# The end of the last expert layer: down(21) before gate(22), two pairs of PSUM banks for the down products, and the combine steps moved on VectorE

## The chip, the cores and the metric

The kernel runs on one core of a Trainium2 chip. The time is device microseconds (us) for one execution of the whole program. Before the change it took 2637.27 us (median of 3 runs, 2632.49 to 2637.51). One further execution was profiled; it took 2634.51 us and its trace spans 2632.6 us.

## What is computed

Two transformer layers over 1024 tokens of width 1024 (layer 0 carries 256 context tokens too). Each layer has a mixer (retention and neighbourhood attention in layer 0, windowed attention in layer 1) and then a mixture of 32 experts, of which each token takes two. The change lies in the experts of layer 1 and in the final norm behind them:

```python
def grouped_expert_mlp(h, expert, weight, w_gu, w_down):
    ...
    def expert_block(args):
        idx, e = args
        gate, up = jnp.split(h_pad[idx] @ w_gu[e], 2, axis=-1)   # 1024 -> 2 x 512
        return (jax.nn.silu(gate) * up) @ w_down[e]              # 512 -> 1024
    y = lax.map(expert_block, (slot_tok.reshape(n_blocks, MOE_BLOCK), block_e))
    y = y.reshape(-1, d) * slot_w[:, None]
    return jnp.zeros((n + 1, d), y.dtype).at[slot_tok].add(y)[:n]

def reference(...):
    for layer in range(DEPTH):
        ...                                       # x = x + g1 * mixer(...)
        x = x + g2 * hierarchical_moe(hx, *moe_w).reshape(x.shape)   # layer 1
    return rms_norm(x, final_g)
```

All data is float32.

## The kernel before

The experts are sorted by how many tokens they got. Layer 1 works in 23 blocks of 128 rows (0 to 22): 14 hold one expert each and 9 hold two experts with 64 rows each (a pair block). Block 21 is a pair, block 22 is the last single expert; block 20 is single.

**One block.** GpSimd (POOL) gathers the rows of block b from the DRAM tensor `h2d`, and VectorE (DVE) transposes them (`rows_in`, line 2940). TensorE (PE) multiplies them in two halves, named `gate(b)` and `up(b)` after the pieces of weights that they use: each half adds four of the eight 128-deep slices to both the gate and the up output (PSUM banks 2 and 3). Then ScalarE (ACT) takes silu of bank 2 (line 2875), DVE multiplies (`mul`, line 2949), and DVE transposes the product into `guT` (`gu_in`, 16 instructions of line 2963). PE makes the down product from it (`down(b)`, banks 5 and 6). DVE scales it by the gate row and evicts it (`result`, line 2981), and POOL scatters it into the DRAM tensor `yd` (`scatter`, line 3058). All three products are line 2734 in the profile. For the last block alone the product is transposed by PE instead (`turn_gu`, line 2744, into bank 4) and copied by DVE (line 2955).

**Order.** The order is written out per engine. PE runs gate(b), up(b), down(b-1) for each b; at the end it runs gate(22), down(21), up(22), turn_gu(22), down(22). DVE runs rows_in(b+1), mul(b), gu_in(b), result(b-1).

**Weights.** Each expert has three pieces of 2 MB (`g`, `u`, `d`); a pair block needs two of each. Six buffers hold them. The class `Moe` lists the pieces in the order of their use and gives each the buffer that comes free first; SyncE (SP) issues the loads in that order, each once its buffer's last reader on PE has finished. It is one queue, so a load that waits holds up those behind it. In layer 1 the last loads are (with what frees the buffer): d20 (down 19), g22 (down 19), d21 and d21' (gate 21, both), u22 (up 21), d22 (up 21).

**The end.** When all scatters but the last have landed (`y_landed`, SP), SP loads from `yd` the two expert rows of each token, eight tiles of 2 x 512 KB, two tiles in flight at most (line 3165). Tiles 0, 1, 4 and 6 are added on DVE (`combine`, lines 3228 and 3229), tiles 2, 3, 5 and 7 on PE with diagonal matrices (`final_pe`, lines 3246 and 3248), which comes behind down(22) in PE's order. ACT sums the squares of each tile and takes the root (lines 3289, 3294), DVE scales it (`fin`, lines 3260 and 3261) and POOL writes it to the output (line 3207). The rows of block 22 don't take the way through `yd`: POOL gathers their other terms (`fix_rows`), DVE adds the result of down(22) straight from `yb` (lines 3268, 2981, 3271, 3277), and POOL writes these rows (line 3213).

Of the kernel before, what the change touches and what calls it, by code (L numbers as in the profile page):

```python
# [18 lines left out]
ALU = mybir.AluOpType  # L19
# [129 lines left out]
def program(nc, A, out):  # L149
    with ExitStack() as ctx:  # L150
# [17 lines left out]
        PS = ctx.enter_context(nc.psum_tensor("PS", [P, 8, 512], F32))  # L168
# [177 lines left out]
        class Moe:  # L346


            def __init__(self, l):
                self.l, self.n = l, f"m{l}"  # L350
                self.blocks, self.pieces, self.at, self.fills = moe_blocks(l), [], {}, [0] * 6
                nb, known = len(self.blocks), {}
                for b in range(nb + 1):
                    for part, k in (("g", b), ("d", b - 1), ("u", b)) if l == 1 and b == nb - 1 else (("g", b), ("u", b), ("d", b - 1)):
                        if not 0 <= k < nb:
                            continue
                        for r, lo, hi in self.blocks[k]["parts"]:
                            if (part, r) not in known:
                                known[part, r] = len(self.pieces)
                                self.pieces.append(dict(part=part, rank=r))  # L360
                            i = known[part, r]
                            self.pieces[i]["last"] = k
                            self.at.setdefault((part, k), []).append((i, lo, hi))
                held = [None] * 6

                def free_at(q):
                    if held[q] is None:
                        return -1
                    x = self.pieces[held[q]]
                    return dict(g=4 * x["last"], u=4 * x["last"] + 1, d=4 * x["last"] + 6)[x["part"]]  # L370
                for i, x in enumerate(self.pieces):
                    q = min(range(6), key=lambda q: (free_at(q), q))
                    self.fills[q] += 1
                    x.update(buf=q, fill=self.fills[q], freed=held[q])
                    held[q] = i
                assert len(self.pieces) == 3 * EXP
# [2375 lines left out]
                                       half == 0 and k == 0, half == 1 and k == 3)  # L2752
            return mm

        def down_product(s, ws):
            for c in range(2):
                for k in range(4):
                    mm = block_product(PS[:, 5 + c, :], guT[s][:, k, :], ws, k, slice(c * 512, c * 512 + 512), k == 0, k == 3)
            return mm

        down_out = PS[:, 5:7, :].rearrange("p b n -> p (b n)")

        def overflow_count(eng, l):
            eng.wait_ge(*done(f"r{l}_ctl", 1))
# [15 lines left out]
        def moe_pe(pe, l):  # L2780
            moe, n = Moe(l), f"m{l}"
            nb = len(moe.blocks)

            def turn(b):
                pe.wait_ge(*done(f"{n}_hb{b % 2}", hb_in(b)))
                if b >= 1:
                    pe.wait_ge(*done(f"{n}_hbT", b))
                rows_turned(b % 2).then_inc(S(f"{n}_tr"), 1)

            def gate(b):  # L2790
                pe.wait_ge(*done(f"{n}_hbT", b + 1))
                if l == 0 and b == 0:
                    pe.wait_ge(*done("ada_ev", EARLY + 1))
                if b >= 1:
                    pe.wait_ge(*done(f"{n}_mul", b))
                half_product(b % 2, 0, moe.weights(pe, "g", b)).then_inc(S(f"{n}_ga"), 1)

            def up(b):
                half_product(b % 2, 1, moe.weights(pe, "u", b)).then_inc(S(f"{n}_gu"), 1)

            def turn_gu(b):
                pe.wait_ge(*done(f"{n}_mul", b + 1))
                gated_turned(b % 2).then_inc(S(f"{n}_gt"), 1)

            def down(b):
                pe.wait_ge(*done(f"{n}_guT", b + 1))
                if l == 0 and b == 0:
                    pe.wait_ge(*done("ada_ev", EARLY + 2))
                if b >= 1:
                    pe.wait_ge(*done(f"{n}_y", b))  # L2810
                down_product(b % 2, moe.weights(pe, "d", b)).then_inc(S(f"{n}_dn"), 1)

            if l == 0:
                ada_mid_product(pe, 1, range(KC))
            else:
                running(6)
            turn(0)
            running(1, bank=3)
            for b in range(nb - l):
                gate(b)  # L2820
                if b == 0:
                    route_shift(pe, l)
                if b == 0:
                    turn(1)
                up(b)
                if b == 0:
                    route_fold(pe, l)
                if b >= 1:
                    down(b - 1)
            if l == 1:  # L2830
                gate(nb - 1)
                down(nb - 2)
                up(nb - 1)
            turn_gu(nb - 1)
            down(nb - 1)
            count = overflow_count(pe, l)
            if l == 0:
                running(6)
                ada_late_product(pe)

            o = f"v{l}"

            def first():
                pe.wait_ge(*done(f"{o}_dve", 1))
                pe.wait_ge(*done(f"{n}_y", nb))
                nt = tiles_of(l)
                for j in range(2):
                    for t in range(nt):
                        mm = nc.tensor.matmul(PS[:, 4, 0:2 * OVF], ovp[j][:, t, :], ovr[j][:, t, :],
                                              start=(j == 0 and t == 0), stop=(j == 1 and t == nt - 1))  # L2850
                mm.then_inc(S(f"{o}_pe"), 1)

            def block(b):
                pe.wait_ge(*done(f"{o}_hb", 16 * b + 16))
                rows_turned(0).then_inc(S(f"{o}_pe"), 1)
                pe.wait_ge(*done(f"{o}_dve", 3 * b + 3))
                pe.wait_ge(*done(f"{o}_w", 48 * b + 48))
                half_product(0, 0, [(R(piece_at[0], 4096).rearrange("p (k n) -> p k n", k=4), 0, P)])
                half_product(0, 1, [(R(piece_at[1], 4096).rearrange("p (k n) -> p k n", k=4), 0, P)]).then_inc(S(f"{o}_pe"), 1)
                pe.wait_ge(*done(f"{o}_dve", 3 * b + 4))  # L2860
                gated_turned(0).then_inc(S(f"{o}_pe"), 1)
                pe.wait_ge(*done(f"{o}_dve", 3 * b + 5))
                down_product(0, [(R(piece_at[2], 4096).rearrange("p (k n) -> p k n", k=4), 0, P)]).then_inc(S(f"{o}_pe"), 1)
            if l == 1:
                return lambda: overflow(pe, l, block, first, count=count)
            overflow(pe, l, block, first, count=count)
# [65 lines left out]
        def moe_dve(dve, l):  # L2932
# [16 lines left out]
                V.tensor_tensor(gub[b % 2], PS[:, 3, :], sg[b % 2], ALU.mult).then_inc(S(f"{n}_mul"), 1)  # L2949

            def gu_in(b):
                if b == nb - 1:
                    dve.wait_ge(*done(f"{n}_gt", 1))
                    dve.wait_ge(*done(f"{n}_dn", b - 1))
                    V.tensor_copy(guT[b % 2].rearrange("p k n -> p (k n)"), PS[:, 4, :]).then_inc(S(f"{n}_guT"), 1)
                    return
# [9 lines left out]
            def result(b):  # L2966
# [11 lines left out]
                dve.wait_ge(*done(f"{n}_dn", b + 1))  # L2978
                if b >= 2:
                    dve.wait_ge(*done(f"{n}_yo{b % 2}", 16 * (b // 2)))  # L2980
                V.tensor_tensor(yb[b % 2], down_out, row, ALU.mult).then_inc(S(f"{n}_y"), 1)  # L2981

            route_first(dve, l)
            rows_in(0)
# [9 lines left out]
            for b in range(1, nb - l):  # L2994
# [3 lines left out]
                if b < nb - 1:  # L2998
                    gu_in(b)
                result(b - 1)  # L3000
            if l == 1:
                result(nb - 2)
                mul(nb - 1)
            gu_in(nb - 1)
            if l == 0:
                result(nb - 1)
            o = f"v{l}"

            def block(b):
# [10 lines left out]
                    dve.wait_ge(*done(f"{o}_sel", b + 1))  # L3020
                    row = gsel
                dve.wait_ge(*done(f"{o}_pe", 4 * b + 5))
                V.tensor_tensor(yb[0], down_out, row, ALU.mult).then_inc(S(f"{o}_y"), 1)

            def first():
                for q in range(2):
# [2 lines left out]
                    dve.wait_ge(*done("ada_mm", ADA))  # L3029
                overflow_places(dve, l)  # L3030
            if l == 1:
                return lambda: result(nb - 1), lambda: overflow(dve, l, block, first, lambda count: again_dve(dve))
            overflow(dve, l, block, first)

        def moe_pool(pool, l):
# [212 lines left out]
                        mm = nc.tensor.matmul(o, wdiag[:, i, j, :], yg[1][t % len(yg[1])][j][:, c], start=False, stop=(j == 1))  # L3248
                mm.then_inc(S("c1_pe"), 1)

        def final_dve(dve, result):
            ch = chain(dve)
            V = nc.vector
            combine = cmb_tile(dve, 1)
# [1 line left out]
            def fin(t):  # L3256
# [5 lines left out]
                                       op0=ALU.mult, op1=ALU.mult).then_inc(S("fin"), 1)  # L3262
            combine(0)
            combine(1)
            dve.wait_ge(*done("fg_in", 16))
            fin(0)
            dve.wait_ge(*done("fx_in", 48))
            ch(V.scalar_tensor_tensor(out=fx_a, in0=fx_b, scalar=wrow[:, 1:2], in1=fx_a, op0=ALU.mult, op1=ALU.add))
            result()
            dve.wait_ge(*done("m1_y", n_blk[1]))  # L3270
            V.scalar_tensor_tensor(out=fx_a, in0=yb[(n_blk[1] - 1) % 2], scalar=wrow[:, 0:1], in1=fx_a, op0=ALU.mult, op1=ALU.add)\
                .then_inc(S("fx_z"), 1)
            fin(1)
            combine(ON_DVE[2])
            dve.wait_ge(*done("fx_rt", 1))
            ch(V.reciprocal(fxr, fxr))
            V.scalar_tensor_tensor(out=fx_a, in0=fx_a, scalar=fxr, in1=fgrow, op0=ALU.mult, op1=ALU.mult).then_inc(S("fx_done"), 1)
            fin(2)
            combine(ON_DVE[3])
            for t in range(3, XT):  # L3280
                fin(t)

# [206 lines left out]
        def _(dve):  # L3489
# [23 lines left out]
            if STAGE < 8:  # L3513
                return
            out_dve(dve, 1)
            result, rest = moe_dve(dve, 1)
            final_dve(dve, result)
            rest()

        @block.gpsimd  # L3520
# [54 lines left out]
```

## Time and profile before

| what | value |
|---|---|
| median of 3 runs | 2637.27 us (2632.49 to 2637.51) |
| the profiled execution | 2634.51 us, span 2632.6 us |
| PE busy | 2505.9 us (95%) |
| DVE busy | 1501.1 us (57%) |
| line 2734 (all expert products) | 1020.6 us busy, 55.4 us idle before it, 41.9 of these for the gate and up weights |
| DMA, mean over the span | 224 GB/s; above 400 GB/s in most slices of the expert stages |

The page says that PE is busy nearly throughout, and that in the expert stages the DMA engines are too: the stretch that the change touches has both at their limit until the last weights are in flight. The shares over the span say nothing on the last 80 us; those have to be read from the timeline and the chain of waits. Times below are us from the start of the span.

### The profile page before, as it was taken

Reading aid. Unit: us, or ns where it says so; the run is one execution under the profiler, and the core shown is the slowest. Engines: PE = TensorE matmul, PEld = TensorE weight load, DVE = VectorE, ACT = ScalarE, POOL = GpSimd, SP = SyncE. Lnnn points to the kernel's source line nnn. Section 1 sums busy time; section 2 is a strip of 40 time slices with the busy share of each in tenths; the row PEclk is TensorE's granted clock in tenths of the full one; section 3 lists DMA queues with packets and bytes.
Section 4 is the critical chain, followed back from the end, with each engine's and each line's share of the span. In section 5 each row is a group of like instructions: output and inputs, shape, how many; then the busy total and the mean of one; then the engine's idle time right before and its main releaser. Section 6 shows DMA issues by size and latency. Waiting matters only on the chain.

```text
span 2632.6 us, 33966 instructions
## 1 busy us (share of the span) xinstructions
PE 2505.9 (95%) x12794; PEld 1241.2 (47%) x12794; DVE 1501.1 (57%) x3270; ACT 562.4 (21%) x1181; POOL 457.7 (17%) x527
## 2 busy tenths in 40 slices
PE   6999999999999998999999899999999999999888
PEld 3444456647755533333333344577745433333333
DVE  3264347228778765555555566677787754354435
ACT  3211111118722100000000231488821000000002
POOL 0043200203011132222220012000011122222202
PEclk9999999999999999999999999899999999999999
DMA  9710111114032799999999810300024799999997
GB/s 379 306 26 0 68 49 39 58 22 104 14 142 82 293 392 423 423 382 404 421 408 382 329 49 1 72 2 1 2 75 160 282 402 421 420 413 421 419 406 282
DMA packets 101998, 590.73 MB, mean 224 GB/s; under 512 B 23742, under 2 KB 27078, under 8 KB 76872
## 3 DMA queue, kind: packets, MB, share of 16 engines
q1 hardware_dynamic: 81832, 535.74, 51.7%
q0 software_dynamic: 17408, 43.34, 4.3%
q10 hardware_dynamic: 2592, 9.44, 0.9%
q8 instruction: 104, 1.70, 0.3%
q14 instruction: 62, 0.51, 0.1%
HBM read 555.00 MB, written 45.99 MB: 228 GB/s over the span
## 4 chain that ended last, share of the span: by engine, by line
PE 77%; DMA 14%; DVE 5%; issue 2%; SPq 1%; POOL 0%; ACT 0%; POOLq 0%; DVEq 0%; ACTq 0%
PE PS L2734 28%; PE PS L1072 11%; DMA ar<-in_expert_w_gu_dram 9%; PE PS L1924 5%; PE PS L1268 5%; PE PS L1936 4%; PE PS L1947 4%; PE PS L2157 4%; PE PS L1458 4%; PE PS L1741 4%; DMA ar<-yd 1%; DMA h2d<-ar 1%; PE PS L2150 1%; PE PS L651 1%; DMA ar<-in_ada_w_dram 1%
## 5 line engine op out<-in xcount | busy, mean ns | idle before, releaser
L2734 PE MATMUL PS<-ar 128*32 128x512 f32 (+2 forms) x4608 | 1020.6, 602 | 55.4 <-DMA ar<-in_expert_w_gu_dram 41.9
L2734 PEld LDWEIGHTS PS<-ar 128*32 128x32 f32 (+2 forms) x4608 | 386.3, 138 | 685.5 <-issue 672.2
L1072 PE MATMUL PS<-ar 128*128 128x512 f32 (+1 forms) x768 | 313.9, 565 | 4.2 <-DMA ar<-in_swa_w_in_dram 2.5
L2949 DVE TENSOR_TENSOR ar<-PS,ar 128x512 f32<-128x512 f32 x48 | 33.1, 690 | 485.6 <-ACT ar L2875 485.6
L2963 DVE STREAM_TRANSPOSE ar<-ar 32x128 f32<-32x128 f32 x736 | 296.1, 402 | 10.9
L2875 ACT ACTIVATE ar<-PS 128x512 f32<-128x512 f32 x48 | 28.7, 597 | 1049.8 <-PE PS L2734 1049.8
L1072 PEld LDWEIGHTS PS<-ar 128*128 128x128 f32 x768 | 144.2, 192 | 150.2 <-issue 141.2
L3050 POOL DMA_INDIRECT ar<-h2d,ar x176 | 177.4, 1008 | 140.4 <-DVE ar L2652 57.4
L1980 DVE CUSTOM_DVE_ANT_0 ar<-PS,ar 128x640 f32<-128x640 f32 (+2 forms) x208 | 158.1, 797 | 71.8 <-PE PS L1924 71.7
L2157 PE MATMUL PS<-ar 128*128 128x512 f32 x392 | 175.2, 597 | 1.5 <-ACT ar L2288 0.9
L3058 POOL DMA_INDIRECT yd<-ar x47 | 48.7, 1035 | 711.9 <-DVE ar L2981 699.9
L2035 ACT ACTIVATE ar<-ar 128x641 f32<-128x641 f32 (+4 forms) x208 | 159.5, 772 | 0.8 <-DVE ar L1980 0.8
L2024 ACT ACTIVATE ar<-PS 128x512 f32<-128x512 f32 (+1 forms) x208 | 133.1, 655 | 71.1 <-PE PS L1936 66.8
L1924 PE MATMUL PS<-ar 64*128 64x256 f32 (+1 forms) x800 | 134.6, 455 | 7.4 <-DVE ar L1980 5.5
L1936 PE MATMUL PS<-cst,ar 128*128 128x128 f32 x944 | 127.5, 281 | 0.1
L1947 PE MATMUL PS<-ar 128*64 128x128 f32 x1888 | 125.6, 278 | 0.0
L1268 PE MATMUL PS<-ar 128*128 128x512 f32 x280 | 124.1, 596 | 0.0
L1936 PEld LDWEIGHTS PS<-cst,ar 128*128 128x128 f32 x944 | 102.4, 142 | 40.6 <-issue 34.0
L2157 PEld LDWEIGHTS PS<-ar 128*128 128x128 f32 x392 | 72.0, 190 | 80.3 <-issue 79.1
L2370 POOL TENSOR_TENSOR ar<-ar 128x512 f32<-128x512 f32 x36 | 50.2, 1405 | 339.8 <-DVE ar L2408 204.3
L1947 PEld LDWEIGHTS PS<-ar 128*64 128x64 f32 x1888 | 101.0, 136 | 17.0 <-issue 16.8
L1990 DVE TENSOR_SCALAR ar<-ar 128x640 f32<-128x640 f32 (+2 forms) x208 | 103.7, 541 | 3.7
(349 smaller groups left out, 2452.5 us busy)
## 6 DMA issues: line engine op xcount, KB each, us to landing
ar<-in_expert_w_gu_dram SPq DMA_DIRECT2D x128, 2048.0 KB, 18.2
ar<-in_expert_w_down_dram SPq DMA_DIRECT2D x64, 2048.0 KB, 17.3
ar<-in_ada_w_dram SPq DMA_DIRECT2D x24, 2048.0 KB, 14.7
ar<-yd SPq DMA_DIRECT2D x36, 512.0 KB, 5.6
ar<-in_ab_w_in_dram SPq DMA_DIRECT2D x6, 2048.0 KB, 9.2
h2d<-ar ACTq DMA_DIRECT2D x18, 512.0 KB, 2.8
ar<-in_x_dram SPq DMA_DIRECT2D x8, 512.0 KB, 13.2
ar<-in_ab_w_out_dram SPq DMA_DIRECT2D x1, 4096.0 KB, 30.6
```

The costliest lines, as they stand in the source:

```text
L1072: mm = nc.tensor.matmul(out_, lhs, rhs, start=(k == 0), stop=(k == KC - 1))
L1268: mm = nc.tensor.matmul(PS[:, bank, :], a[:, k, :], b[k], start=fresh and k == 0, stop=k == 3, skip_group_check=not fresh)
L1924: mm = nc.tensor.matmul(score_cols(a, half, at, keys.shape[1]), u["q"][rows_], keys[rows_], start=True, stop=True)
L1936: tr = nc.tensor.transpose(turned_cols(to, P), xat[layer][2 * (i % 3) + a][:, c * P:c * P + P], ident)
L1947: mm = nc.tensor.matmul(slot_of(i)[64 * a:64 * a + 64], half["vs"][c], ptb[layer][i % 2][:, turned_at(a, half["n"]) + c * P:][:, 0:P], sta ...
L1980: nc.vector.tensor_tensor_reduce(out=xat[layer][b][:, 0:w], in0=score_cols(a, half, half["segs"][0][1], w), in1=half["bias"], scale=-SCALE ...
L2024: nc.scalar.activation(ptb[layer][i % 2][:, at:at + w], turned_cols(at, w), ACT.Copy).then_inc(S(f"{n}_pt"), 1)
L2035: nc.scalar.activation(x, x, ACT.Exp, bias=amx[:, b:b + 1], scale=-1.0, accum_out=sums[:, b:b + 1]).then_inc(S(f"{n}_e"), 1)
L2157: mm = nc.tensor.matmul(PS[:, bank, :], a[:, k, :], b[:, k, :], start=fresh and k == 0, stop=k == 3, skip_group_check=not fresh)
L2734: mm = nc.tensor.matmul(out[at:to], lhsT[:, at:to], w[:, k, cols], start=start, stop=stop)
L2963: last = V.transpose(guT[b % 2][32 * a:32 * a + 32, :, m], gub[b % 2][m, P * a:P * a + P].rearrange("p (m k) -> p k m", k=4))
L3050: pool.indirect_dma_start(out=hb[b % 2][:, 256 * j:256 * j + 256], out_offset=None, in_=h2q, in_offset=bass.IndirectOffsetOnAxis(ap=src4_i ...
```

## The change

1. PE: down(21) comes before gate(22), right behind down(20). Block 21's product is transposed by PE (turn_gu(21)) between the two column halves of down(20), and DVE copies it (line 2955's copy) in place of the 16 transposes. turn_gu(22) also waits until the copy of block 21 is out of bank 4.
2. The down products of odd blocks go to banks 0 and 1, those of even blocks to 5 and 6, in both layers; down(b) waits for result(b-2) and no longer for result(b-1).
3. The piece list: d21 and d21' stand ahead of g22. The buffers become: d21 freed by down 19, d21' and g22 by gate 21.
4. DVE: mul(22) and the copy of block 22 come behind combine(0) and combine(1). Behind them stand fin(0), fin(1), combine(4), then the rows of block 22 with result(22), then combine(6).

```diff
@@ class Moe
-                    for part, k in (("g", b), ("d", b - 1), ("u", b)) if l == 1 and b == nb - 1 else (("g", b), ("u", b), ("d", b - 1)):
+                    for part, k in (("d", b - 1), ("g", b), ("u", b)) if l == 1 and b == nb - 1 else (("g", b), ("u", b), ("d", b - 1)):
@@
-        def down_product(s, ws):
+        def down_product(s, ws, at=5, amid=None):
             for c in range(2):
+                if amid is not None and c == 1:
+                    amid()
                 for k in range(4):
-                    mm = block_product(PS[:, 5 + c, :], ...)
+                    mm = block_product(PS[:, at + c, :], ...)
...
+        def down_bank(b):
+            return 0 if b % 2 else 5
@@ moe_pe
             def turn_gu(b):
                 pe.wait_ge(*done(f"{n}_mul", b + 1))
+                if l == 1 and b == nb - 1:
+                    pe.wait_ge(*done(f"{n}_guT", b))
...
-                if b >= 1:
-                    pe.wait_ge(*done(f"{n}_y", b))
-                down_product(b % 2, moe.weights(pe, "d", b)).then_inc(S(f"{n}_dn"), 1)
+                if b >= 2:
+                    pe.wait_ge(*done(f"{n}_y", b - 1))
+                down_product(b % 2, moe.weights(pe, "d", b), down_bank(b), amid).then_inc(S(f"{n}_dn"), 1)
...
                 if b >= 1:
-                    down(b - 1)
+                    down(b - 1, (lambda: turn_gu(nb - 2)) if l == 1 and b == nb - 2 else None)
             if l == 1:
+                down(nb - 2)
                 gate(nb - 1)
-                down(nb - 2)
                 up(nb - 1)
@@ moe_dve
             def gu_in(b):
-                if b == nb - 1:
-                    dve.wait_ge(*done(f"{n}_gt", 1))
+                if b >= nb - 1 - l:
+                    dve.wait_ge(*done(f"{n}_gt", b - nb + 2 + l))
...
-            if l == 1:
+            if l == 0:
+                gu_in(nb - 1)
+                result(nb - 1)
+            else:
                 result(nb - 2)
-                mul(nb - 1)
-            gu_in(nb - 1)
-            if l == 0:
-                result(nb - 1)
...
-                return lambda: result(nb - 1), lambda: overflow(...)
+                return lambda: (mul(nb - 1), gu_in(nb - 1)), lambda: result(nb - 1), lambda: overflow(...)
@@ final_dve
             combine(0)
             combine(1)
+            gated()
             dve.wait_ge(*done("fg_in", 16))
             fin(0)
+            fin(1)
+            combine(ON_DVE[2])
             dve.wait_ge(*done("fx_in", 48))
             ...                                  # block 22's rows: first term, result(22), second term
-            fin(1)
-            combine(ON_DVE[2])
+            combine(ON_DVE[3])
             dve.wait_ge(*done("fx_rt", 1))
             ...
             fin(2)
-            combine(ON_DVE[3])
```

The order on PE at the end of layer 1. First before the change: down(20), gate(22), the pair product down(21) (64-row parts), up(22), turn_gu(22) and the start of down(22). The `m0_` names are the semaphores that both layers share: `w0` to `w5` a weight buffer's load, `y` the results, `guT` the transposed products, `mul` and `hbT` the steps of those names.

```order
L2734 MATMUL PS<-ar 128x512 [waits m0_w0,m0_y,m0_guT]
L2734 MATMUL PS<-ar 128x512 x7
L2734 MATMUL PS<-ar 128x512 [waits m0_w5,m0_mul,m0_hbT]
L2734 MATMUL PS<-ar 128x512 x7
L2734 MATMUL PS<-ar 64x512 [waits m0_w2,m0_w4,m0_y,m0_guT]
L2734 MATMUL PS<-ar 64x512 x15
L2734 MATMUL PS<-ar 128x512 [waits m0_w1]
L2734 MATMUL PS<-ar 128x512 x7
L2744 MATMUL PS<-cst,ar 128x128 [waits m0_mul]
L2744 MATMUL PS<-cst,ar 128x128 x3
L2734 MATMUL PS<-ar 128x512 [waits m0_w3,m0_y,m0_guT]
L2734 MATMUL PS<-ar 128x512 x7
```

And after the change:

```order
L2734 MATMUL PS<-ar 128x512 [waits m0_w0,m0_y,m0_guT]
L2734 MATMUL PS<-ar 128x512 x3
L2744 MATMUL PS<-cst,ar 128x128 [waits m0_mul]
L2744 MATMUL PS<-cst,ar 128x128 x3
L2734 MATMUL PS<-ar 128x512 x4
L2734 MATMUL PS<-ar 64x512 [waits m0_w5,m0_w2,m0_y,m0_guT]
L2734 MATMUL PS<-ar 64x512 x15
L2734 MATMUL PS<-ar 128x512 [waits m0_w4,m0_mul,m0_hbT]
L2734 MATMUL PS<-ar 128x512 x7
L2734 MATMUL PS<-ar 128x512 [waits m0_w1]
L2734 MATMUL PS<-ar 128x512 x7
L2744 MATMUL PS<-cst,ar 128x128 [waits m0_guT,m0_mul]
```

The four transposes of block 21 now split down(20), and the 16 instructions of down(21) stand ahead of gate(22).

The order on DVE from mul(21) on, before:

```order
L2949 TENSOR_TENSOR ar<-PS,ar 128x512 [waits m0_gu,m0_silu]
L2963 STREAM_TRANSPOSE ar<-ar 32x4x32 [waits m0_dn,m0_mul]
L2963 STREAM_TRANSPOSE ar<-ar 32x4x32 x15
L2981 TENSOR_TENSOR ar<-PS,ar 128x1024 [waits m0_yo0,m0_dn]
L2981 TENSOR_TENSOR ar<-PS,ar 128x1024 [waits m0_yo1,m0_dn]
L2949 TENSOR_TENSOR ar<-PS,ar 128x512 [waits m0_gu,m0_silu]
L2955 COPY ar<-PS 128x512 [waits m0_dn,m0_gt]
L3228 SCALAR_TENSOR_TENSOR ar<-ar 128x1024 [waits c0_y0]
L3229 SCALAR_TENSOR_TENSOR ar<-ar 128x1024 [waits chain_DVE]
L3228 SCALAR_TENSOR_TENSOR ar<-ar 128x1024 [waits c0_y1]
L3229 SCALAR_TENSOR_TENSOR ar<-ar 128x1024 [waits chain_DVE]
```

And after:

```order
L2959 TENSOR_TENSOR ar<-PS,ar 128x512 [waits m0_gu,m0_silu]
L2965 COPY ar<-PS 128x512 [waits m0_dn,m0_gt]
L2991 TENSOR_TENSOR ar<-PS,ar 128x1024 [waits m0_yo0,m0_dn]
L2991 TENSOR_TENSOR ar<-PS,ar 128x1024 [waits m0_yo1,m0_dn]
L3237 SCALAR_TENSOR_TENSOR ar<-ar 128x1024 [waits c0_y0]
L3238 SCALAR_TENSOR_TENSOR ar<-ar 128x1024 [waits chain_DVE]
L3237 SCALAR_TENSOR_TENSOR ar<-ar 128x1024 [waits c0_y1]
L3238 SCALAR_TENSOR_TENSOR ar<-ar 128x1024 [waits chain_DVE]
L2959 TENSOR_TENSOR ar<-PS,ar 128x512 [waits m0_gu,m0_silu]
L2965 COPY ar<-PS 128x512 [waits m0_dn,m0_gt]
L3269 RECIPROCAL ssq<-ssq 128x1 [waits n1_rt0,cos_in0]
```

The sixteen transposes are one copy, and mul(22) with its copy (lines 2949 and 2955 before, 2959 and 2965 after) stand behind both combines, which wait for the loads of tiles 0 and 1 (`c0_y0`, `c0_y1`).

The order on SP, before: g22, d21, d21' (`dn` is a finished down product, `ga` a finished gate; line 387 waits and reads the expert's number).

```order
L387 TENSOR_LOAD ar [waits m0_dn]
L387 ISA x2
L2726 ISA
L2726 DMA ar<-in_expert_w_gu_dram 128x4096
L387 TENSOR_LOAD ar [waits m0_ga]
L387 ISA x2
L2724 ISA
L2724 DMA ar<-in_expert_w_down_dram 128x4096
L387 TENSOR_LOAD ar [waits m0_ga]
L387 ISA x2
L2724 ISA
L2724 DMA ar<-in_expert_w_down_dram 128x4096
```

And after: d21, d21', g22 begins.

```order
L387 TENSOR_LOAD ar [waits m0_dn]
L387 ISA x2
L2724 ISA
L2724 DMA ar<-in_expert_w_down_dram 128x4096
L387 TENSOR_LOAD ar [waits m0_ga]
L387 ISA x2
L2724 ISA
L2724 DMA ar<-in_expert_w_down_dram 128x4096
L387 TENSOR_LOAD ar [waits m0_ga]
L387 ISA x2
L2726 ISA
L2726 DMA ar<-in_expert_w_gu_dram 128x4096
```

Only the kind of piece behind each wait differs; the waits of the three loads are the same.

## Rows read from the trace of the kernel before

**Rows 1.** Busy times by stretch: PE, PEld, DVE, ACT, POOL, PEclk, DMA share, GB/s.
```profile
2550.00:2555.00 5.00, 2.59 (x7) 0.87 (x9) 0.00 (x0) 0.00 (x0) 0.00 (x0) 0.65 1.01 430
...
2601.00:2633.00 32.00, 21.24 (x48) 8.87 (x48) 21.96 (x26) 11.08 (x24) 10.00 (x9) 0.90 0.77 294
```

**Rows 2.** Chain of waits, its last part: start, us, what.
```profile
2552.41 30.97 PE PS L2734 x96
...
2583.40 1.24 DVE ar L2981
...
2585.40 3.30 DMA yd<-ar
...
2612.66 6.29 DMA ar<-yd
```

**Rows 3.** Timeline of PE: start, us, what, count, idle before and releaser.
```profile
2493.31 8.78 PE L2734 MATMUL PS<-ar 128*64 128x512 f32 x32 [4.17 <-DVE ar L2940]
2504.82 34.90 PE L2734 MATMUL PS<-ar 128*64 128x512 f32 x112 [2.72 <-DMA ar<-in_expert_w_gu_dram]
2541.22 7.09 PE L2734 MATMUL PS<-ar 128*64 128x512 f32 x32 [1.51 <-DMA ar<-in_expert_w_gu_dram]
2552.41 38.01 PE L2734 MATMUL PS<-ar 128*64 128x512 f32 x112 [4.10 <-DMA ar<-in_expert_w_gu_dram]
2591.83 0.75 PE L2744 MATMUL PS<-cst,ar 128*128 128x128 f32 x4 [1.41 <-DVE ar L2949]
2593.37 7.13 PE L2734 MATMUL PS<-ar 128*128 128x512 f32 x16 [0.78 <-DVE ar L2955]
2601.91 1.10 PE L3246 MATMUL PS<-ar,cst 128*128 128x512 f32 x2 [1.41 <-DMA ar<-yd]
...
2618.99 1.12 PE L3246 MATMUL PS<-ar,cst 128*128 128x512 f32 x2 [1.25 <-DMA ar<-yd]
...
2622.52 1.88 PE L3248 MATMUL PS<-ar 128*128 128x512 f32 x4
```

**Rows 4.** Timeline of ACT, the silu of blocks 21 and 22.
```profile
2562.44 0.60 ACT L2875 ACTIVATE ar<-PS 128x512 f32<-128x512 f32 x1 [29.11 <-PE PS L2734]
2590.46 0.60 ACT L2875 ACTIVATE ar<-PS 128x512 f32<-128x512 f32 x1 [27.41 <-PE PS L2734]
```

**Rows 5.** Timeline of SP's queue: the last weight loads.
```profile
2540.48 0.33 SPq L2724 DMA_DIRECT2D ar<-in_expert_w_down_dram  x1
2541.59 0.33 SPq L2726 DMA_DIRECT2D ar<-in_expert_w_gu_dram  x1
2549.06 1.65 SPq L2724 DMA_DIRECT2D ar<-in_expert_w_down_dram  x2
```

**Rows 6.** Loads issued at 2549.06, 2550, 2564.29; scatter at 2572.41: us to landing.
```profile
ar<-in_expert_w_down_dram SPq DMA_DIRECT2D x1, 2048.0 KB, 18.2
...
ar<-in_expert_w_down_dram SPq DMA_DIRECT2D x1, 2048.0 KB, 21.9
...
ar<-in_expert_w_down_dram SPq DMA_DIRECT2D x1, 2048.0 KB, 20.2
...
yd<-ar POOLq DMA_INDIRECT x1, 11.5
```

**Rows 7.** Timeline of DVE: mul, copy and the two combines.
```profile
2591.09 0.69 DVE L2949 TENSOR_TENSOR ar<-PS,ar 128x512 f32<-128x512 f32 x1 [6.46 <-ACT ar L2875]
2592.62 0.69 DVE L2955 COPY ar<-PS 128x512 f32<-128x512 f32 x1 [0.84 <-PE PS L2744]
2594.12 1.29 DVE L3228 SCALAR_TENSOR_TENSOR ar<-ar 128x1024 f32<-128x1024 f32 x1 [0.81 <-DMA ar<-yd]
...
2600.62 1.28 DVE L3229 SCALAR_TENSOR_TENSOR ar<-ar 128x1024 f32<-128x1024 f32 x1
```

**Rows 8.** Stretches as in rows 1: the DMA engines behind the last weights.
```profile
2579.00:2581.00 2.00, 2.00 (x12) 0.61 (x10) 0.00 (x0) 0.00 (x0) 0.00 (x0) 1.00 0.23 88
...
2585.00:2587.00 2.00, 2.00 (x6) 0.94 (x5) 0.00 (x0) 0.00 (x0) 0.97 (x1) 1.00 0.05 18
```

More of the change, by code:

```diff
@@ L2753, in half_product, with down_out @@
             return mm
-        def down_product(s, ws):
+        def down_product(s, ws, at=5, amid=None):
             for c in range(2):
+                if amid is not None and c == 1:
+                    amid()
                 for k in range(4):
-                    mm = block_product(PS[:, 5 + c, :], guT[s][:, k, :], ws, k, slice(c * 512, c * 512 + 512), k == 0, k == 3)
+                    mm = block_product(PS[:, at + c, :], guT[s][:, k, :], ws, k, slice(c * 512, c * 512 + 512), k == 0, k == 3)
             return mm
-        down_out = PS[:, 5:7, :].rearrange("p b n -> p (b n)")
+        def down_bank(b):
+            return 0 if b % 2 else 5
+        def down_out(b):
+            return PS[:, down_bank(b):down_bank(b) + 2, :].rearrange("p b n -> p (b n)")
         def overflow_count(eng, l):
@@ L2802, in turn_gu, with down @@
                 pe.wait_ge(*done(f"{n}_mul", b + 1))
+                if l == 1 and b == nb - 1:
+                    pe.wait_ge(*done(f"{n}_guT", b))
                 gated_turned(b % 2).then_inc(S(f"{n}_gt"), 1)
-            def down(b):
+            def down(b, amid=None):
                 pe.wait_ge(*done(f"{n}_guT", b + 1))
@@ L2980, in result @@
                     dve.wait_ge(*done(f"{n}_yo{b % 2}", 16 * (b // 2)))
-                V.tensor_tensor(yb[b % 2], down_out, row, ALU.mult).then_inc(S(f"{n}_y"), 1)
+                V.tensor_tensor(yb[b % 2], down_out(b), row, ALU.mult).then_inc(S(f"{n}_y"), 1)
             route_first(dve, l)
@@ L3022, in block @@
                 dve.wait_ge(*done(f"{o}_pe", 4 * b + 5))
-                V.tensor_tensor(yb[0], down_out, row, ALU.mult).then_inc(S(f"{o}_y"), 1)
+                V.tensor_tensor(yb[0], down_out(0), row, ALU.mult).then_inc(S(f"{o}_y"), 1)
             def first():
@@ L3031, in moe_dve @@
             if l == 1:
-                return lambda: result(nb - 1), lambda: overflow(dve, l, block, first, lambda count: again_dve(dve))
+                return lambda: (mul(nb - 1), gu_in(nb - 1)), lambda: result(nb - 1), lambda: overflow(dve, l, block, first, lambda count: again_dve(dve))
             overflow(dve, l, block, first)
@@ L3249, in final_pe, with final_dve @@
                 mm.then_inc(S("c1_pe"), 1)
-        def final_dve(dve, result):
+        def final_dve(dve, gated, result):
             ch = chain(dve)
@@ L3515, in _ @@
             out_dve(dve, 1)
-            result, rest = moe_dve(dve, 1)
-            final_dve(dve, result)
+            gated, result, rest = moe_dve(dve, 1)
+            final_dve(dve, gated, result)
             rest()
```

## The prediction

> **What bounds the kernel now.** I read the page for the shares, then busy times by stretch, then the chain of waits from 2550 us on, then each engine's own timeline there. In the expert stage PE and the DMA engines are both at their limit: at 2550 to 2555 the DMA share is 1.01 at 430 GB/s while PE waits for weights [rows 1]. The tail behind it is what the change edits, and the chain says what sets it [rows 2]: 96 matmul records from 2552.41 for 30.97 us, result(21) on DVE, the scatter of block 21 (issued 2585.40, landed 3.30 later, at 2588.70), then loads from `yd`, the last of which lands at 2618.95; PE's sum of tile 7 follows [rows 3], and the span ends at 2632.6. So the end hangs on when block 21's scatter has landed.
>
> There is a second chain, hardly shorter. PE's own timeline [rows 3] shows down(22) from 2593.37 for 7.13 us, to 2600.5, then the sums of tiles 2, 3, 5, 7 from 2601.91 to 2624.40 (the last row's 2622.52 + 1.88). In these 22.5 us PE waits only 1.25, ahead of tile 7, and 1.41 ahead of tile 2. PE has thus 2.7 us of slack between down(22) and the end, and needs 21.2 us of work behind down(22) however early the loads land. From PE's last sum to the end of the span it is 8.2 us (ACT's square, DVE's scaling, POOL's write).
>
> **The change, part by part.** First where down(21) ends. A half of a block, or a down product, takes 7.0 us: 34.90 us for 112 records is five of them [rows 3] (32 records in a pair block, 16 in a single one). up(21) starts at 2552.41 and is over when silu(21) starts, at 2562.44 [rows 4]. Before, down(20), gate(22) and down(21) followed, to 2583.38. Now: half of down(20) 3.5, turn_gu(21) 0.75 (the row of line 2744), the other half 3.5, so 2570.2; down(21) to 2577.2; gate(22) to 2584.2; up(22) to 2591.2. Before, up(22) ended when silu(22) started, at 2590.46 [rows 4], so the only price on PE up to here is 0.75 us. Down(21) ends 6.2 us earlier.
>
> What must be ready for that. guT(21): silu 0.60 [rows 4] and mul 0.69 [rows 7] end at about 2563.8, before the first half of down(20) is done, and the copy (0.69) beside the second half; the 16 transposes go. The banks: down(21) writes banks 0 and 1 while result(20) still reads 5 and 6, so its wait goes, and nothing is late next, as result(19) is long done. In the rest of both layers the new banks change no price: result(b-1) stands on DVE within 10 us of the down product, and the next down product comes 14 us later (two halves of 7.0). I take that edit at nothing; if the two bank pairs cost something, it would show over all 48 blocks. The weights: in SP's queue d21 takes g22's place (issued 2541.59), d21' keeps the issue at 2549.06, g22 follows at 2550 [rows 5]. The load issued at 2549.06 landed 18.2 us later, at 2567.3, the next 21.9 later, at 2572.3 [rows 6]. Down(21) needs d21' at 2570.2 and gate(22) its piece at 2577.2, so both are hidden, by 2.9 and 4.9 us. If d21' took 21.9 us, down(21) would start 0.8 us late. u22 and d22 keep their places.
>
> Next, the landing of block 21's scatter. Result(21) runs 2577.2 to 2578.4, and as before the scatter is issued 0.76 us behind it, at 2579.2. Before, it met idle DMA engines (share 0.05 at 2585 to 2587 [rows 8]) and took 3.3 us. Now it comes while d22 is in flight: that load, issued at 2564.29, took 20.2 us, to 2584.5, and its last part crawls at 88 GB/s on a quarter of the engines [rows 8]. The scatter ahead of it in the queue, block 20's, issued 2572.41 behind the same weights, took 11.5 us, to 2583.9 [rows 6]. The bounds are 3.3 us (2582.5) and 11.5 us (2590.7). I take a landing at 2585.8: when block 20's scatter and the weights are through, plus some 1.5 us for its own rows. That is 2.9 us earlier than before, not 6.2.
>
> Then DVE, which is where I think the gain goes. From the landing (2588.70) to the end of combine(1) (2600.62 + 1.28 = 2601.90 [rows 7]) it took 13.2 us, DVE waiting for the loads of tiles 0 and 1. The new order puts mul(22) behind both combines, so mul(22) can't start before 2585.8 + 13.2 = 2599.0, though silu(22) is done at 2591.9. Queued behind mul(22) are turn_gu(22), down(22) and all of PE's 24 matmuls for four tiles, and behind these ACT's squares and DVE's `fin`. From mul(22)'s start at 2591.09 to down(22)'s end at 2600.5 it was 9.4 us [rows 3, 7]. So down(22) ends at 2608.4, 7.9 us later than before. The slack takes 2.7 of it: PE's sums end at 2608.4 + 21.2 = 2629.6 in place of 2624.40, **+5.2 us**. The earlier loads help no more, since PE no longer waits for them.
>
> Last, TensorE's clock. PE now stands still from 2591.2 to 2599.8, and again for the copy. After the idle of 4.10 us at 2548 the granted clock was 0.65 of full (1.2 GHz for most of the stretch) at 2550 to 2555 [rows 1], and the next half took 10.0 us (2552.41 to 2562.4) instead of 7.0; after 4.17 us of idle a half took 8.78 us in place of 7.0; after 1.51 it took 7.09, and after 2.72 none of the five halves was longer [rows 3]. So long an idle costs 1.8 to 3.0 us; none of these rows shows one of 8.6 us. I take the mean, **+2.4 us**, on down(22). The lower bound is nothing, the upper 3.0 plus 0.75 for the transposes at the low clock.
>
> The Trainium skill (TensorE: Matmul & The Clock Gate, Part 4: PE-mode transpose) says that transposes don't count as activity for the gate, which would leave the clock low through turn_gu(22) and on into down(22). By that rule the term would be the upper bound, 3.75, and the total +9.0. No row here tells it apart.
>
> The sum: 5.2 + 2.4 = +7.6 us, so a span of 2640.2 and an execution of 2642.1 us, against the profiled 2634.51. The median shown (2637.27) lies 2.8 us above the profiled execution; with the same 7.6 on it, 2644.9 us. The moved combine(4), combine(6) and fin(1) cost nothing: DVE has them done before PE's last two tiles, which come at 2619 to 2630.
>
> **The rivals.**
> *Early landing.* Block 21's scatter could pass the weights and land 3.3 us after its issue, at 2582.5. For it: only a quarter of the engines still works on weights at 2579 to 2581 [rows 8]. Against it: the 11.5 us of block 20's scatter in the same queue, whose rows were still moving then. Everything behind moves 3.3 us earlier: +4.3 us with the slow clock (2641.6), +1.9 with a clock that stays up (2639.2). Both are no change that can be told.
> The rule beside it is in the Trainium skill (DMA: Bandwidth & Descriptors, Queues, rings and completion order): each engine takes turns between queues packet by packet. By it a scatter waits for little more than its own queue and this rival would hold; the 11.5 us speak against it.
>
> *The gain that was there to take: not slower.* If the loads of tiles 0 and 1 came so early that DVE is done with both combines when silu(22) ends (2591.9), down(22) would follow up(22) as before, 10.1 us behind its end, at 2601.3. PE's sums, no longer waiting, end at 2622.5: -1.9 us (2635.4). It decides at a landing before 2591.9 - 13.2 = 2578.7, which is before the scatter is even issued, unless the loads themselves get faster on emptier queues. This is also the most that the tail can give, as PE's work from 2552.41 on is 0.75 us more and otherwise unbroken. So "faster" needs something I don't see.
>
> *Late landing.* 11.5 us as for block 20: landing 2590.7, later than before. +12.5 us (2649.8). Against it: by 2584.5 the weights are through.
>
> **How the numbers follow.** About 0.2% (5.3 us) is what a measurement of this kernel can tell from no change. Forecast (+7.6, own range +4.5 to +10.5 or 2642 to 2648): 0.50, of which 0.04 falls within 5.3. Late landing 0.10, slower. Early landing, or a clock that stays up (+5.2 or less): 0.26, of which 0.24 same, 0.02 faster by scatter of the runs. The not-slower rival 0.08: 0.05 same, 0.03 faster. Something unforeseen 0.06: half same, half faster. Slower 0.46 + 0.10 = 0.56; same 0.04 + 0.24 + 0.05 + 0.03 = 0.36; faster 0.08. The range runs from the best case less the spread of the medians, 2634, to a little over the late landing, 2651.
>
> **What would show it.** In the profile after: the silu of block 21 still at about 2562.4; block 21's result starting near 2577; its scatter taking more than 3.3 us; on PE an idle stretch of some 8 us between up(22) and line 2744, put down to DVE; DVE's line 2959 for block 22 directly behind the second combine (line 3238), starting near 2599; down(22) longer than 7.1 us with a granted clock under 1; no DMA wait ahead of any of PE's four tiles; PE's last sum ending near 2632. I am wrong if PE's idle before line 2744 is under 3 us, if down(21) waits for weights, or if the stages before 2550 us changed in length, which would mean that the bank pairs matter.

## The result, and the profile after

The changed kernel takes 2645.53 us (median of 6 runs, 2642.09 to 2648.42), the kernel before in the same rounds 2634.88 (2631.67 to 2639.58): 1.004 of before, 95% interval 1.0026 to 1.0054. It is slower, as forecast (2644.9 us). By the ratio that is 7 to 14 us, by the medians 10.6; +7.6 was forecast. That the forecast time fits to 0.6 us is partly luck: it was built on a median of 2637.27 us, 2.4 above the one that the kernel before has over all six runs.

The profiled execution took 2648.42 us, with a span of 2646.6, and was the slowest of the six. Part of its distance to before is scatter from stretches in which the order of instructions is the same: its first expert product of layer 0 starts at 912.79 us, before's at 909.53, and nothing of the change has run by then. So I measure the tail from a fixed place, the start of silu(21): from there to the end it was 70.2 us before (2562.44 to 2632.6, [rows 4]) and is 79.2 us now (2567.39 to 2646.6). That is 9.0 us more.

The chain of waits of the changed kernel, its last part (start, us, what), answers to [rows 2]:

```profile
2581.96 1.24 DVE ar L2991
...
2583.95 7.90 DMA yd<-ar
...
2594.61 8.53 DMA ar<-yd
...
2605.69 0.69 DVE ar L2959
2606.38 0.04 issue
2606.43 1.14 PE PS L2744 x4
...
2608.34 9.48 PE PS L2734 x16
2617.82 0.86 PE PS L3255 x2
...
2636.70 1.73 PE PS L3257 x4
```

The new links are the last five that name an instruction. Before, the chain went from loads of `yd` to loads of `yd` and touched PE only for tile 7. Now it leaves the loads at tile 1, passes through mul(22) on DVE (line 2959), turn_gu(22), down(22), and then all 24 of PE's matmuls without a gap. PE's timeline shows the same from its side, against [rows 3]:

```profile
2558.70 12.29 PE L2734 MATMUL PS<-ar 128*64 128x512 f32 x40 [3.92 <-DMA ar<-in_expert_w_gu_dram]
2570.82 0.63 PE L2744 MATMUL PS<-cst,ar 128*128 128x128 f32 x4
2571.29 24.55 PE L2734 MATMUL PS<-ar 128*128 128x512 f32 x72
2606.43 1.13 PE L2744 MATMUL PS<-cst,ar 128*128 128x128 f32 x4 [10.59 <-DVE ar L2959]
2608.34 9.48 PE L2734 MATMUL PS<-ar 128*128 128x512 f32 x16 [0.78 <-DVE ar L2965]
2617.66 1.02 PE L3255 MATMUL PS<-ar,cst 128*128 128x512 f32 x2
```

The second half of down(20), down(21), gate(22) and up(22) run unbroken (24.55 us, no wait for weights or banks). Then PE stands for 10.59 us, put down to DVE's mul(22), and down(22) takes 9.48 us in place of 7.13. DVE did this meanwhile, against [rows 7]:

```profile
2597.31 1.28 DVE L3237 SCALAR_TENSOR_TENSOR ar<-ar 128x1024 f32<-128x1024 f32 x1 [14.13 <-DMA ar<-yd]
...
2603.16 1.29 DVE L3237 SCALAR_TENSOR_TENSOR ar<-ar 128x1024 f32<-128x1024 f32 x1 [3.25 <-DMA ar<-yd]
2604.49 1.28 DVE L3238 SCALAR_TENSOR_TENSOR ar<-ar 128x1024 f32<-128x1024 f32 x1
2605.69 0.68 DVE L2959 TENSOR_TENSOR ar<-PS,ar 128x512 f32<-128x512 f32 x1
```

It waited 14.13 and 3.25 us for tiles 0 and 1, with mul(22) queued behind, whose input (silu(22)) was ready at 2596.5. By stretch, with the columns of [rows 1]:

```profile
2588.00:2590.00 2.00, 2.00 (x6) 0.90 (x5) 0.00 (x0) 0.00 (x0) 0.00 (x0) 1.00 0.26 109
...
2600.00:2606.00 6.00, 0.00 (x0) 0.00 (x0) 2.80 (x3) 1.58 (x4) 0.00 (x0) 0.50 0.96 361
2606.00:2613.00 7.00, 5.79 (x10) 2.82 (x11) 4.84 (x7) 1.25 (x3) 2.17 (x2) 0.50 0.95 351
```

The granted clock is at the lower of its levels (0.50, 1.2 GHz) while PE stands still, and stays there into down(22). In the first row block 21's scatter is in flight while the DMA share is only 0.26.

### The profile page after: what moved, and what is told of

It reads as the page before. It is cut to its first block, busy times and chain, and to the rows that moved or that the text cites. A ratio compares the mean times of both kernels' runs of the same rounds, so it can differ in the third digit from the quotient of the medians.

```text
span 2646.6 us, 33960 instructions
## 1 busy us (share of the span) xinstructions
PE 2505.3 (95%) x12798; PEld 1241.4 (47%) x12798; DVE 1497.2 (57%) x3255; ACT 562.5 (21%) x1181; POOL 457.9 (17%) x527
## 4 chain that ended last, share of the span: by engine, by line
PE 76%; DMA 14%; DVE 6%; SPq 1%; issue 1%; POOL 1%; ACT 0%; POOLq 0%; DVEq 0%; ACTq 0%
PE PS L2734 28%; PE PS L1072 11%; DMA ar<-in_expert_w_gu_dram 9%; PE PS L1924 5%; PE PS L1268 5%; PE PS L2157 4%; PE PS L1936 4%; PE PS L1947 4%; PE PS L1458 4%; PE PS L1741 4%; DMA ar<-in_ada_w_dram 1%; DMA ar<-h2d,ar 1%; DMA h2d<-ar 1%; PE PS L2150 1%; PE PS L651 1%
## 5 line engine op out<-in xcount | busy, mean ns | idle before, releaser
L2973 DVE STREAM_TRANSPOSE ar<-ar 32x128 f32<-32x128 f32 x720 | 289.7, 402 | 10.7
## 6 DMA issues: line engine op xcount, KB each, us to landing
ar<-in_ada_w_dram SPq DMA_DIRECT2D x24, 2048.0 KB, 14.6
```

What stands on the lines that cost most here:

```text
L2973: last = V.transpose(guT[b % 2][32 * a:32 * a + 32, :, m], gub[b % 2][m, P * a:P * a + P].rearrange("p (m k) -> p k m", k=4))
```

## The experiments

The theory: the whole loss is in the tail, and is mul(22) behind the combines, made larger by the slow clock. Each kernel below ran in 5 rounds beside the kernel before; "tail" is from silu(21) to the end in its profile (before 70.2, changed 79.2).

**Bank pairs alone, on the kernel before.**

```diff
-                    mm = block_product(PS[:, 5 + c, :], ...)
+                    mm = block_product(PS[:, at + c, :], ...)      # at = 0 for odd blocks, 5 for even
-                if b >= 1:
-                    pe.wait_ge(*done(f"{n}_y", b))
+                if b >= 2:
+                    pe.wait_ge(*done(f"{n}_y", b - 1))
```

> The kernel before with part 2 of the change alone (down products of odd blocks into banks 0 and 1, waiting for result(b-2)). Theory A (the whole loss is in the last 80 us: mul(22) behind the combines, and the clock): no change, within 2 us of before, and the silu of each block in layers 0 and 1 at the same distance from the first as before. Rival B (the changed kernel is 10.6 us slower by medians and its tail explains 7.5, so some 3 us come from the bank pairs in the other 46 blocks): about 3 us slower, with matmul stretches of line 2734 longer or with new waits on DVE.

Measured 1.0001 of before (0.9989 to 1.0012), tail 69.9. No loss in the other blocks shows. The interval reaches 3.2 us, so rival B's 3 us lies just inside it; what speaks against it as well is that in the second profile of the changed kernel (below) the tail alone is 9.5 us longer than before, as much as its ratio says of the whole.

**mul(22) first, on the changed kernel.**

```diff
-            combine(0)
-            combine(1)
             gated()
+            combine(0)
+            combine(1)
```

> The changed kernel with mul(22) and the copy of block 22 put back ahead of combine(0) and combine(1), all else as changed. Theory A (DVE's order is the loss): PE's idle before turn_gu(22) falls from 10.6 to about 1.4 us, down(22) takes 7.1 us and ends 10.1 us behind up(22), no slow clock; 1.5 to 2 us faster than before, 9 to 12 us faster than the changed kernel. Rival B (down(21) ahead of gate(22), or the new order of the weights, costs by itself): PE waits for weights ahead of down(21) or gate(22), and the time stays 3 us or more above before.

Measured 1.0014 (1.0002 to 1.0026), tail 74.3: over half of the loss is gone, but it isn't faster than before, so theory A missed here. Rival B's sign, a wait for weights on PE ahead of down(21) or gate(22), isn't there either. PE, one stretch by its columns, then POOL in this kernel:

```profile
2592.86 0.75 PE L2744 MATMUL PS<-cst,ar 128*128 128x128 f32 x4 [1.41 <-DVE ar L2959]
2594.39 8.83 PE L2734 MATMUL PS<-ar 128*128 128x512 f32 x16 [0.78 <-DVE ar L2965]
...
2621.18 1.13 PE L3255 MATMUL PS<-ar,cst 128*128 128x512 f32 x2 [1.50 <-DMA ar<-yd]
```

```profile
2596.00:2598.00 2.00, 2.00 (x4) 0.73 (x3) 1.80 (x2) 1.11 (x2) 0.00 (x0) 0.50 1.04 418
```

```profile
2603.87 1.00 POOL L3216 DMA_INDIRECT out_dram<-ar  x1 [0.30 <-issue]
2623.63 1.82 POOL L3222 DMA_INDIRECT out_dram<-ar  x1 [18.76 <-DVE ar L3270]
...
2632.37 0.98 POOL L3216 DMA_INDIRECT out_dram<-ar  x1 [0.30 <-issue]
```

PE's idle is 1.41 again. Yet down(22) took 8.83 us, not the 7.1 expected: the granted clock fell to 0.50 inside it, behind no more idle than in the kernel before (1.41 and 0.78), where it took 7.13. This costs nothing at the end, since PE waits 1.50 us for tile 7's load afterwards.

The tail is 4.1 us longer than before's, and two things make it up. First, POOL's write of block 22's rows (line 3222) starts only at 2623.6, since DVE's scaling of them (line 3288, at 2619.13) now stands behind combine(6), which waits for tile 6. All later writes stand behind it, 1.3 us apart, and the last is issued at 2632.4, when PE's last sum has been over for 5.8 us (2626.6). The span ends 10.7 us behind that sum, in place of 8.2 before, which is 2.5 of the 4.1. This is a second price of the change, hidden in the changed kernel because PE was later still. Second, PE's last sum itself ends 1.6 us later, counted from silu(21), because tile 7's load lands 58.1 us behind silu(21) and not 56.5. Why it does is not shown: the loads ahead of it ran beside a second output write, which fin(1)'s early place allows, but nothing was run to tell.

**mul(22) late alone, on the kernel before.**

```diff
             combine(0)
             combine(1)
+            gated()                      # mul(22) and the copy, taken out of the place before combine(0)
```

> The kernel before with mul(22) and the copy of block 22 put behind combine(0) and combine(1), all else as before (down(21) behind gate(22), no second pair of banks). Theory A: block 21's scatter lands as before, both combines end 13.2 us later, down(22) 9.4 us behind that; PE's sums end 8.1 us later than before, and with the slow clock 10.5: 8 to 11 us slower, at least as slow as the changed kernel, since that one has an earlier landing. Rival B (the loss comes from the swap on PE): within 2 us of before.

Measured 1.0031 (1.0020 to 1.0042), tail 79.9. One edit makes the whole loss. PE in this kernel:

```profile
2602.59 1.12 PE L2744 MATMUL PS<-cst,ar 128*128 128x128 f32 x4 [12.15 <-DVE ar L2949]
2604.50 9.06 PE L2734 MATMUL PS<-ar 128*128 128x512 f32 x16 [0.79 <-DVE ar L2955]
```

**The changed kernel again.**

> The changed kernel again, on the same chip and in the same rounds as the three above. Theory A: the tail behind up(21) is 7.5 us longer than before in the profile, so 6 to 9 us slower, and the 10.6 us of the first medians were partly scatter. Rival B (other blocks lose too): 10 us or more again.

Measured 1.0036 (1.0021 to 1.0051), 9.5 us with 5.5 to 13.5 around it, which fits both the theory's 6 to 9 and rival B's 10 or more. The tail, 79.7, is 9.5 us over before's and so covers the ratio without a loss elsewhere. In this execution the load of d21' was late by a little (PE waited 0.78 us), the one wait for weights that I had put at 2.9 us of margin, and the scatter of block 21 took longer (PE's timeline, then the chain):

```profile
2568.24 21.02 PE L2734 MATMUL PS<-ar 128*64 128x512 f32 x64 [0.78 <-DMA ar<-in_expert_w_down_dram]
```

```profile
2577.36 8.98 DMA yd<-ar
```

**PE kept busy before turn_gu(22), on the changed kernel.**

```diff
                 up(nb - 1)
+                running(11, bank=7)      # 11 matmuls of constants into an unused bank
             turn_gu(nb - 1)
```

> The changed kernel with 11 matmuls of the constants into the unused bank 7 between up(22) and turn_gu(22): 9.5 us of work that fill PE's idle of 10.6 us. Theory A (the idle lowers TensorE's clock and costs 2 us): turn_gu(22) 0.75 instead of 1.13 us, down(22) 7.1 instead of 9.5, 2.5 to 3 us faster than the changed kernel. Rival B (down(22) is slow for another reason, such as the loads that run beside it): down(22) stays at 8.7 to 9.5 us, same time as the changed kernel.

Measured 1.0016 (1.0007 to 1.0024), tail 76.8, 2.4 to 2.9 us under the changed kernel's two profiles. PE:

```profile
2593.05 9.61 PE L2118 MATMUL PS<-cst 128*128 128x512 f32 x22
2604.17 0.75 PE L2744 MATMUL PS<-cst,ar 128*128 128x128 f32 x4 [1.51 <-DVE ar L2960]
2605.70 7.13 PE L2734 MATMUL PS<-ar 128*128 128x512 f32 x16 [0.78 <-DVE ar L2966]
```

With work of no use to the result in the gap, turn_gu(22) and down(22) are back at 0.75 and 7.13 us. The DMA engines were as busy beside down(22) as in the changed kernel (share 0.99, against 0.92), so the loads don't slow it.

**Without the load of d22, on the changed kernel.**

```diff
+                        if l == 1 and part == "d" and k == nb - 1:
+                            ...                              # block 22 uses d21' instead
+                            continue
```

> The changed kernel without the load of d22: down(22) multiplies by d21' in its place, which leaves that computation wrong. Theory A (block 21's scatter takes 8 to 9 us, not 3.3, because the last weights are still in flight): it lands 3.5 to 5 us after its issue, mul(22) starts 4 us earlier, and the kernel is 3 to 5 us faster than the changed one. Rival B (the scatter waits for block 20's scatter ahead of it in its own queue): still 7 us or more, same time as the changed kernel.

Measured 1.0009 (0.9998 to 1.0019), tail 73.1. The chain:

```profile
2580.46 3.53 DMA yd<-ar
...
2585.39 8.06 DMA ar<-yd
```

The scatter lands in 3.53 us, nearly as on idle engines, so without the last weights it isn't held up. That doesn't make rival B fall: block 20's scatter, 7 us ahead in the same queue, also lands sooner (7.9 us here, 11.6 in the changed kernel), at 2581.3, ahead of this one's landing at 2584.0. Whether block 21's scatter waits for the weights directly, or for block 20's that waits for them, this run doesn't tell apart. The landings of the seven profiles with the two bank pairs, the swap on PE and d22 loaded lean to the weights: block 21's scatter lands 0.6 to 0.9 us behind d22 in all of them, and 3.3 to 4.6 us behind block 20's.

**DVE's whole order as before, PE's swap kept.**

```diff
+            gated()
             combine(0)
             combine(1)
-            gated()
             ...
             fin(0)
-            fin(1)
-            combine(ON_DVE[2])
             ...                          # block 22's rows, result(22)
+            fin(1)
+            combine(ON_DVE[2])
```

> The changed kernel with DVE's whole order as before: mul(22) first, and block 22's rows ahead of fin(1) and combine(4). In the run with mul(22) alone put back, POOL's write of block 22's rows waited until 2623.6 and seven writes stood behind it at 1.3 us each, which set the end 10.8 us after PE's last sum in place of 8.2. Theory A (DVE's order alone costs): the end follows PE's last sum by 8.2 us again; 1 to 2 us faster than before, 4 to 5 faster than that run. Rival B (the swap on PE brings loads and writes together and so costs by itself): still 3 us above before.

Measured 0.9989 (0.9981 to 0.9998), tail 70.2. PE, and the end of the chain:

```profile
2593.07 0.75 PE L2744 MATMUL PS<-cst,ar 128*128 128x128 f32 x4 [1.41 <-DVE ar L2959]
2594.60 7.13 PE L2734 MATMUL PS<-ar 128*128 128x512 f32 x16 [0.78 <-DVE ar L2965]
```

```profile
2579.77 7.93 DMA yd<-ar
...
2613.31 6.44 DMA ar<-yd
...
2619.80 1.12 PE PS L3255 x2
```

The chain runs through the loads again, as before the change. A second time:

> PE's swap with DVE's order as before, once more beside the one above. Theory A: 0.9989 of before again, within its interval. Rival B (that ratio was scatter, since from the silu of block 21 to the end its profile shows 70.2 us as before's does): 0.9995 or more.

Measured 0.9990 (0.9979 to 1.0001), tail 69.2. Two measurements agree on 2.6 to 2.9 us less than before; one of the two intervals holds 1. The tails (70.2 and 69.2 against before's 70.2) give at most 1.0 of it, so where the rest comes from, if it is real, is open.

**One bank pair, on the changed kernel** (`down_bank` returns 5 always, and down(b) waits for result(b-1)).

> The changed kernel with all down products in banks 5 and 6 again. Theory A: down(21) waits for result(20), 1.3 us between the two down products, result(21) 1.3 us later; as the landing hangs on the weights too, 0 to 1.5 us slower than the changed kernel. Rival B (banks 0 and 1 cost something in the last blocks): faster than the changed kernel.

Measured 1.0027 (1.0018 to 1.0036), tail 80.3, with a gap of 1.36 us ahead of down(21) on PE. Against the changed kernel no difference can be told: block 21's scatter lands 24.7 us behind silu(21), against 24.5 there, though it is issued 1.4 us later.

**Tile 7 on DVE, tile 6 on PE**, with DVE's order as before.

```diff
-        ON_PE = (2, 3, 5, 7)
+        ON_PE = (2, 3, 5, 6)
-            fin(2)
-            combine(ON_DVE[3])
-            for t in range(3, XT):
+            for t in range(2, 6):
+                fin(t)
+            combine(ON_DVE[3])
+            for t in range(6, XT):
```

> The version with PE's swap and DVE's order as before, and with tile 6 summed on PE and tile 7 on DVE in place of the other way round (combine(7) behind fin(5)). In that version the end follows the landing of tile 7: 5.3 us of PE sums, then ACT, DVE and POOL. Theory A (the landing of the last tile bounds the tail, so its sum should be the short one): DVE needs 2.6 us in place of PE's 5.3, the end comes 1.5 to 2.7 us earlier, 4 to 5 us faster than before. Rival B (POOL's writes at 1.3 us each stand in line and set the end): under 1 us faster than the same version without it.

Measured 1.0000 (0.9988 to 1.0012), tail 70.5: a miss for theory A, and partly for rival B's reason. PE, then POOL:

```profile
2614.18 1.12 PE L3255 MATMUL PS<-ar,cst 128*128 128x512 f32 x2 [0.58 <-DMA ar<-yd]
...
2622.87 1.88 PE L3257 MATMUL PS<-ar 128*128 128x512 f32 x4
```

```profile
2628.54 1.44 POOL L3216 DMA_INDIRECT out_dram<-ar  x1 [3.91 <-DVE ar L3270]
2630.29 0.98 POOL L3216 DMA_INDIRECT out_dram<-ar  x1 [0.31 <-issue]
```

Tiles 5 and 6 both stand on PE now and tile 5 comes only at 2614.2, so PE ends at 2624.8, 10.6 us behind tile 5, and that is where the chain runs. From silu(21) it is 60.4 us to that end, 1.6 less than with tile 7 on PE (62.0). But the writes of tiles 6 and 7 then stand in line on POOL, and the span ends 10.1 us behind PE's last sum in place of 8.2, which takes the 1.6 us back.

## Why the prediction was right

Its steps, by the trace of the changed kernel, counted from silu(21):

| step | forecast | measured |
|---|---|---|
| to the start of result(21) | 14.8 | 14.6 |
| its end and the scatter's issue | 2.0 | 2.0 |
| scatter to its landing | 6.6 | 7.9 (9.0 in the second profile) |
| landing to mul(22), behind both combines | 13.2 | 13.8 |
| mul(22) to the end of down(22), with the slow clock | 11.8 | 12.1 |
| PE's four tiles | 21.2 | 20.6 |
| to the end of the span | 8.2 | 8.2 |
| sum | 77.8 | 79.2 |

**The mechanism** held at every place: DVE's order, PE without a wait for loads, and the gain of the earlier down(21) mostly eaten by the landing (result(21) starts 6.4 us earlier from silu(21), the scatter lands 1.8 earlier). That mul(22) behind the combines is the cause is shown twice over: added alone it costs the same (1.0031), and with DVE's order as before the loss is gone (0.9989).

**The term that was mis-sized** is the scatter's landing, "2585.8: when block 20's scatter and the weights are through, plus some 1.5 us". It took 7.9 and 9.0 us from its issue, not 6.6. Without d22's load it is 3.5, so the weights are behind it, as said. In the changed kernel block 20's scatter (issued 2576.93, 11.6 us) had landed at 2588.5, d22 (issued 2569.23, 21.9 us) at 2591.1 and this one at 2591.85. Before, d22 needed 20.2 us, so the weights ended 1.7 us later than I took from [rows 6], while the landing came 0.7 us behind them and not 1.3. Together with an issue 0.2 us earlier than forecast that makes the 1.3 us of the row. The early landing, my first rival, is refuted for this kernel: five more profiles with the two bank pairs, the swap and d22 loaded show 7.6 to 8.5 us, and the one with one bank pair, where the scatter is issued 1.4 us later, 6.8. The rule of the Trainium skill beside it (DMA: Bandwidth & Descriptors, Queues, rings and completion order) did not carry over to a time here, though the trace doesn't contradict it: of the rows of both scatters POOL's queue moved 0.42 MB from 2585 to 2587, beside the weights, and the last 0.14 MB took until 2592. So the scatter is not held back as a whole; its last rows are late.

**The clock** cost 2.35 us on down(22) and 0.38 on turn_gu(22), 2.7 against the 2.4 taken, and the filled gap gives it back. The mean taken from rows with 4 us of idle was good for 10.6 us too: in the kernel without d22's load PE stood for only 4.39 us, and the two took 2.8 us longer. But long idle is not the whole of it, as the 8.83 us of down(22) behind 1.41 and 0.78 us show ("mul(22) first"); five other profiles with these two gaps have 7.13. The upper bound of 3.75, which the Trainium skill's rule on transposes (TensorE: Matmul & The Clock Gate, Part 4: PE-mode transpose) would have made, was not reached (1.9 in the second profile, 3.1 in the one with one bank pair); whether transposes count as activity is not settled by this.

**What I had wrong without paying for it.** "The moved combine(4), combine(6) and fin(1) cost nothing" holds only while PE is the bound. With mul(22) first, the block 22 rows behind combine(6) put 2.5 us between PE's last sum and the end, part of a tail of 74.3 us, against 70.2 with all of DVE's order restored. And the best case (-1.9 us) tied two things together that are apart. Down(22) directly behind up(22) needs no earlier loads, only mul(22) ahead of the combines. The gain does need them: with mul(22) ahead the two profiles show tails of 70.2 and 69.2 us, not 68.3, because PE still waits for the load of tile 7 (1.41 and 0.77 us).

## What to carry to other kernels

In an in-order engine's queue, a short instruction that another engine waits for belongs ahead of one that waits for a transfer, even if the transfer is expected first; ask of every such pair what each one's lateness costs, here 10 us of PE against nothing. A transfer issued earlier doesn't land earlier by as much when it then runs beside what it used to run behind. And when a chain on one engine has only 2.7 us of slack against the one that sets the end, look at it before shortening the other.

## What the runs showed of the hardware

The last weight load ends slowly: before and after, the DMA share falls to a quarter (0.23 at 2579 to 2581 before, 0.26 at 2588 to 2590 after, about 100 GB/s) in the last 6 to 8 us of the last 2 MB load. A 512 KB scatter issued into that takes 6.8 to 9.0 us, in place of 3.3 to 3.6. The share is a mean over the 16 engines; whether four of them work or all of them a quarter of the time, the rows don't tell, and why was not tried.

TensorE's clock fell to 0.50 in every profile in which PE stood for 4.4 to 12.2 us ahead of turn_gu(22), and turn_gu(22) and down(22) together took 1.9 to 3.1 us longer, no more for the longest of these gaps than for the shortest. With 9.6 us of useless matmuls in the gap it stayed at 1.00.

The two short gaps around turn_gu(22) (1.41 and 0.78 us) left down(22) at 7.13 us in five profiles (before and with DVE's order restored among them), but at 8.83 us with mul(22) first (granted clock 0.50 at 2596 to 2598), with the same work in front of them: the same gaps may or may not bring the clock down.
